# Router logits from transposed residual rows between the W_o products, the norm factor applied to the logits, and normed rows written by ScalarE

## The edit

In the new kernel PE transposes the residual rows `xr` themselves, half a row tile at a time, between and within the W_o groups; the copies into `hT` apply the gain, and the logits are formed from them. The norm factor `rstd` of a token, which is one number for each row of the logits, is applied to the logits together with the bias. ACT writes the normed rows `hn` (still permuted) for the gather, which waits for them with a semaphore of its own. Since `xr` isn't permuted, the router's weights and a copy of the gain are loaded in chunk order: one DMA for each weight tensor, in runs of 4 and 32 floats, where there was one for each layer. The overflow branch makes its own transposes of `hn`. Declarations, semaphores, counts and the sizes of `stage` and `gains` (34 columns for 18) are left out of the diff below.

```diff
...
@@ -363,7 +365,8 @@
                     load(lam_v[:, i, :, :], to_all(g), angles_in)
                 load(xr[:, :, :], x.rearrange("b (t p) d -> p (b t) d", p=P), x_loaded)
                 load(stage[0:L * KD, :], ln1_g.rearrange("l (c p) -> (l c) p", p=P), rows_in)
-                load(stage[L * KD:L * KD + L, :], subln_g, rows_in)
+                load(stage[L * KD:2 * L * KD, :], ln2_g.rearrange("l (c p) -> (l c) p", p=P), rows_in)
+                load(stage[2 * L * KD:2 * L * KD + L, :], subln_g, rows_in)
 
             def later_params():
 
@@ -378,9 +381,10 @@
             def router_params():
                 load(br[:, :, 0:G], to_all(b_router_group), late_in)
                 load(br[:, :, G:G + E], to_all(b_router_expert), late_in)
-                for i in range(L):
-                    load(w_route[:, i, :, 0:G], w_router_group[i].rearrange("(p c) n -> p c n", p=P), late_in)
-                    load(w_route[:, i, :, G:G + E], w_router_expert[i].rearrange("(p c) n -> p c n", p=P), late_in)
+                load(w_route[:, :, :, 0:G].rearrange("p l c n -> p (l c) n"),
+                     w_router_group.rearrange("l (c p) n -> p (l c) n", p=P), late_in)
+                load(w_route[:, :, :, G:G + E].rearrange("p l c n -> p (l c) n"),
+                     w_router_expert.rearrange("l (c p) n -> p (l c) n", p=P), late_in)
 
             def pair_chunk(l, p, i):
 
...
@@ -543,6 +547,7 @@
                     last.then_inc(h_hi_ready, 1)
                 act.wait_ge(params_in, 16 * PARAMS)
                 act.activation(gain2_now[:, :], gain2[:, bass.ds(l, 1), :].rearrange("p a k -> p (a k)"), ACT.Copy)
+                act.activation(route_gain[:, :], gains[:, bass.ds(l * KD + L * KD, KD)], ACT.Copy)
                 act.activation(w_fz_hi[:, :, :], w_fz[:, bass.ds(l, 1), :, :].rearrange("p a c n -> p (a c) n"),
                                ACT.Copy).then_inc(fz_w_hi, 1)
                 split_hi(1, 0, 2)
@@ -614,10 +619,14 @@
 
                 for t in range(TT):
                     act.wait_ge(hT_psum, l * 8 + 4 + 2 * t + 2)
-                    for c in range(KD // 2, KD):
+                    for c in range(4, 8 - 2 * t):
                         last = act.activation(hT[:, c, P * t:P * (t + 1)], ps[:, 2 * t + 1, P * (c % 4):P * (c % 4 + 1)],
-                                              ACT.Copy, scale=gain2_now[:, c:c + 1])
+                                              ACT.Copy, scale=route_gain[:, c:c + 1])
                     last.then_inc(hT_act, 1)
+                    act.wait_ge(rstd_ready, l * len(STATS) + NORM2 + t + 1)
+                    act.activation(hn[:, t, :].rearrange("p (k q) -> p k q", k=KD),
+                                   xr[:, t, :].rearrange("p (q k) -> p k q", k=KD), ACT.Copy,
+                                   scale=rstd[:, NORM2 + t, 0:1]).then_inc(hn2_ready, 1)
                 act.wait_ge(centred, l + 1)
                 act.activation(exp_g[:, :, :], exp_g[:, :, :], ACT.Exp)
                 act.activation(exp_x[:, :, :, :], exp_x[:, :, :, :], ACT.Exp).then_inc(route_exp, 1)
...
@@ -713,14 +722,7 @@
                 def normed(k, t):
 
                     dve.wait_ge(rstd_ready, l * len(STATS) + (k + t + 1))
-                    if k == NORM2:
-
-                        dve.tensor_scalar(hn[:, t, :].rearrange("p (k q) -> p k q", k=KD),
-                                          xr[:, t, :].rearrange("p (q k) -> p k q", k=KD), rstd[:, k + t, 0:1], None,
-                                          ALU.mult).then_inc(hn_ready, 1)
-                    else:
-                        dve.tensor_scalar(hn[:, t, :], xr[:, t, :], rstd[:, k + t, 0:1], None,
-                                          ALU.mult).then_inc(hn_ready, 1)
+                    dve.tensor_scalar(hn[:, t, :], xr[:, t, :], rstd[:, k + t, 0:1], None, ALU.mult).then_inc(hn_ready, 1)
 
                 def split_lo(n, q, quarters):
 
@@ -950,34 +952,44 @@
                     dve.wait_ge(wo_psum, l * 4 + 2 * t + h + 1)
                     xh = xr[:, t, 512 * h:512 * (h + 1)]
                     dve.scalar_tensor_tensor(out=xh, in0=ps[:, 4 + 2 * t + h, :], scalar=0.5, in1=xh, op0=ALU.mult,
+                                             op1=ALU.add).then_inc(x_ready, 1)
+
+                def transposed(t, h):
+
+                    bank, at, n = (0, 6, 2) if h else (2 * t, 0, 4)
+                    g2 = route_gain[:, at:at + n].unsqueeze(2).broadcast_to([P, n, P])
+                    dve.wait_ge(hT_psum, l * 8 + 4 + 2 * t + h + 1)
+                    dve.tensor_tensor(hT[:, at:at + n, P * t:P * (t + 1)],
+                                      ps[:, bank, 0:n * P].rearrange("p (c s) -> p c s", c=n), g2,
+                                      ALU.mult).then_inc(hT_dve, 1)
+
+                def logits(t):
+
+                    bias = br[:, bass.ds(l, 1), :].rearrange("p a n -> p (a n)")
+                    dve.wait_ge(rstd_ready, l * len(STATS) + (NORM2 + t + 1))
+                    dve.wait_ge(logits_psum, l * TT + t + 1)
+                    dve.scalar_tensor_tensor(out=lg_x[:, t].rearrange("p g e -> p (g e)"), in0=ps[:, 4 + t, G:G + E],
+                                             scalar=rstd[:, NORM2 + t, 0:1], in1=bias[:, G:G + E], op0=ALU.mult,
                                              op1=ALU.add)
-
-                def transposed(t):
-
-                    g2 = gain2[:, bass.ds(l, 1), 0:KD // 2].rearrange("p a k -> p (a k)").unsqueeze(2).broadcast_to([P, KD // 2, P])
-                    dve.wait_ge(hT_psum, l * 8 + 4 + 2 * t + 1)
-                    dve.tensor_tensor(hT[:, 0:KD // 2, P * t:P * (t + 1)],
-                                      ps[:, 2 * t, :].rearrange("p (c s) -> p c s", c=4), g2,
-                                      ALU.mult).then_inc(hT_dve, 1)
-
-                for t in range(TT):
-                    residual(t, 0)
-                    if t:
-                        transposed(t - 1)
-                    residual(t, 1)
-                    done()
-                    square_mean(NORM2, t)
-                    normed(NORM2, t)
-                transposed(TT - 1)
-
+                    dve.scalar_tensor_tensor(out=lg_g[:, t, :], in0=ps[:, 4 + t, 0:G],
+                                             scalar=rstd[:, NORM2 + t, 0:1], in1=bias[:, 0:G], op0=ALU.mult,
+                                             op1=ALU.add)
+
+                residual(0, 0)
+                residual(0, 1)
+                transposed(0, 0)
+                done()
+                square_mean(NORM2, 0)
+                residual(1, 0)
+                transposed(1, 0)
+                residual(1, 1)
+                done()
+                square_mean(NORM2, 1)
+                transposed(1, 1)
 
                 dve.wait_ge(late_in, 16 * LATE)
-                dve.wait_ge(logits_psum, l + 1)
-                for t in range(TT):
-                    bias = br[:, bass.ds(l, 1), :].rearrange("p a n -> p (a n)")
-                    dve.tensor_tensor(lg_x[:, t].rearrange("p g e -> p (g e)"), ps[:, 4 + t, G:G + E], bias[:, G:G + E],
-                                      ALU.add)
-                    dve.tensor_tensor(lg_g[:, t, :], ps[:, 4 + t, 0:G], bias[:, 0:G], ALU.add)
+                logits(0)
+                logits(1)
                 done()
 
 
@@ -1155,6 +1167,12 @@
                 most = dve.value_load(flags[0:1, 0:1], min_val=0, max_val=T)
                 before = dve.value_load(flags[0:1, 1:2], min_val=0, max_val=L)
                 with dve.If(most > CAP):
+                    dve.wait_ge(ov_hT_psum, before + 1)
+                    for b in range(4):
+                        g2 = gain2_now[:, 2 * b:2 * b + 2].unsqueeze(2).broadcast_to([P, 2, T])
+                        last = dve.tensor_tensor(hT[:, 2 * b:2 * b + 2, :],
+                                                 ps[:, b, :].rearrange("p (c s) -> p c s", c=2), g2, ALU.mult)
+                    last.then_inc(ov_hT_sb, 1)
                     with dve.Fori(0, E) as e:
                         for f in range(KF):
                             dve.wait_ge(ov_silu, before * (4 * E) + 4 * e + (f + 1))
...
@@ -1363,21 +1381,24 @@
                 for b in range(4):
                     branch(1, b)
 
-                def normed_transposes(t):
-                    pe.wait_ge(hn_ready, l * 4 + 2 + t + 1)
-                    for c in range(KD):
-                        last = nc.tensor.transpose(ps[:, 2 * t + c // 4, P * (c % 4):P * (c % 4 + 1)],
-                                                   hn[:, t, P * c:P * (c + 1)], ident[:, :])
-                        if c % 4 == 3:
-                            last.then_inc(hT_psum, 1)
-
-                def router_logits(t):
-                    pe.wait_ge(hT_act, l * 2 + t + 1)
-                    pe.wait_ge(hT_dve, l * 2 + t + 1)
-                    last = group(ps[:, 4 + t, 0:G + E],
-                                 [(hT[:, c, P * t:P * (t + 1)],
```

(63 more changed lines are left out.)

## What the kernel has to compute

```python
for l in range(DEPTH):                                   # DEPTH = 2
    ...                                                  # norm, projections, two attention branches, gates
    x = x + (g_a * ya + g_f * yf) @ w_o[l]
    h2 = rms_norm(x, ln2_g[l]).reshape(b * s, dm)        # x * rsqrt(mean(x*x) + 1e-6) * ln2_g
    y = hierarchical_moe(h2, ...)
    x = x + y.reshape(b, s, dm)

def hierarchical_moe(h, w_rg, b_rg, w_re, b_re, w_gate, w_up, w_down):
    p_group = softmax(h @ w_rg + b_rg); p_g_top, g_idx = top_k(p_group, 1)
    lg_sel = (h @ w_re + b_re)[the 8 experts of that group]
    p_exp = softmax(lg_sel); p_e_top, e_idx = top_k(p_exp, 2); p_e_top = p_e_top / sum(p_e_top)
    ...                                                  # SwiGLU of the two experts, weighted, summed
```

## Where the time went without the edit

| what | value |
|---|---|
| time of the kernel before, median of 3 | 1433.24 us (1428.33 to 1434.1) |
| the profiled execution: its own time / its span | 1428.38 us / 1426.7 us |
| busy: PE, DVE, ACT, POOL | 93%, 39%, 23%, 5% |
| DMA over the span | 326 GB/s, 463.36 MB read |
| stretch 987 to 1016 us (expert pairs): PE busy, DMA share, rate | 28.05 of 29.00 us, 1.01, 420 GB/s |
| stretch 954 to 957 us (gather of the first pair): PE clock, DMA share, rate | 0.73, 0.08, 33 GB/s |
| issue of the fourth projection chunk, after the router's parameters | from 36.44 us |

### Profiler output for the unedited kernel

One profiled execution on the slowest core, in us unless ns is written; L12 is line 12 of the kernel. 1 busy time (PEld: TensorE's weight loads), 2 busy tenths in 40 slices (PEclk: granted clock), 3 DMA queues, 4 the chain that ended last, 5 costly groups with the idle time before them and its releaser, 6 DMA issues.

```text
span 1426.7 us, 18686 instructions
## 1 busy us (share of the span) xinstructions
PE 1324.2 (93%) x7201; PEld 778.7 (55%) x7201; DVE 563.0 (39%) x1048; ACT 334.5 (23%) x518; POOL 70.9 (5%) x62
## 2 busy tenths in 40 slices
PE   4989997999999999999959999979999999999997
PEld 3878996444444444444348799954444444444442
DVE  5767774122222222222267676732222222222322
ACT  4446531111111111111144465211111111111111
POOL 1430000000000000000015200000000000000000
PEclk9999997999999999999979999979999999999999
DMA  7542449898899999999745334579979999999995
GB/s 228 182 177 73 190 182 383 347 421 352 351 422 422 422 422 422 422 422 422 322 167 180 137 119 177 228 308 421 421 283 422 422 422 422 422 422 422 423 421 223
DMA packets 88462, 465.22 MB, mean 326 GB/s; under 512 B 11075, under 2 KB 12117, under 8 KB 39253
## 3 DMA queue, kind: packets, MB, share of 16 engines
q1 hardware_dynamic: 88404, 464.43, 80.4%
HBM read 463.36 MB, written 1.05 MB: 326 GB/s over the span
## 4 chain that ended last, share of the span: by engine, by line
issue 61%; PE 31%; POOL 3%; DVE 2%; POOLq 2%; ACT 0%; DVEq 0%
PE ps L1423 16%; PE ps L1473 8%; PE ps L1181 7%; POOL rstd L503 3%; POOLq L502 2%; DVE qkT L1062 1%; PE ps L1460 1%; DVE xr L1085 1%; DVE xr L1092 0%; PE ps L1369 0%; DVE hn L718 0%; ACT hT L618 0%; ACT qkd_split L634 0%; ACT qkT L629 0%; POOLq L500 0%
## 5 line engine op out<-in xcount | busy, mean ns | idle before, releaser
L1423 PE MATMUL ps<-ring,qkd 128*64 128x512 f32 x1824 | 403.0, 594 | 0.0
L1423 PEld LDWEIGHTS ps<-ring,qkd 128*64 128x64 f32 x1824 | 128.5, 137 | 254.6 <-issue 254.6
L1473 PE MATMUL ps<-ring,qkT 128*64 128x512 f32 x992 | 219.9, 595 | 1.5 <-ACT qkT L629 1.5
L1195 PE MATMUL ps<-ring_split 128*128 128x256 f32 (+1 forms) x448 | 153.8, 343 | 1.8 <-DVE ring_split L742 1.2
L1085 DVE TENSOR_TENSOR xr<-xr,ps 128x512 f32<-128x512 f32 x120 | 77.1, 684 | 188.3 <-PE ps L1181 188.3
L1196 PE MATMUL ps<-ring_split 128*128 128x256 f32 (+1 forms) x448 | 148.3, 331 | 0.0
L1197 PE MATMUL ps<-ring_split 128*128 128x256 f32 (+1 forms) x448 | 148.1, 331 | 0.0
L1473 PEld LDWEIGHTS ps<-ring,qkT 128*64 128x64 f32 x992 | 68.5, 137 | 128.8 <-issue 125.2
L728 DVE TENSOR_TENSOR ring_split<-ring,ring_split 128x2048 fp32r<-128x2048 f32 (+1 forms) x60 | 127.5, 2144 | 5.0 <-ACT ring_split L531 5.0
L1076 DVE SCALAR_TENSOR_TENSOR qkT_split<-ps,slot_gate,qkd_split 128x512 fp32r<-128x512 f32 x64 | 48.0, 751 | 205.0 <-ACT qkd_split L634 205.0
L1181 PE MATMUL ps<-pT_split,hn 128*128 128x128 f32 x1024 | 123.6, 280 | 0.9 <-DVE pT_split L1046 0.9
(11 more groups left out here) (233 smaller groups left out, 1254.6 us busy)
## 6 DMA issues: line engine op xcount, KB each, us to landing
ring<-in_w_exp_down_dram SPq DMA_DIRECT2D x62, 2048.0 KB, 13.0
ring<-in_w_exp_gate_dram SPq DMA_DIRECT2D x58, 2048.0 KB, 15.0
ring<-in_w_exp_up_dram SPq DMA_DIRECT2D x56, 2048.0 KB, 15.0
ring<-in_w_in_dram SPq DMA_DIRECT2D x20, 2048.0 KB, 7.8
qkT<-in_w_exp_gate_dram SPq DMA_DIRECT2D x4, 2048.0 KB, 13.8
ring<-in_w_o_dram SPq DMA_DIRECT2D x4, 2048.0 KB, 8.4
vq<-in_w_exp_up_dram SPq DMA_DIRECT2D x4, 2048.0 KB, 15.3
ring<-in_w_diff_out_dram SPq DMA_DIRECT2D x2, 2048.0 KB, 7.5
```

The costliest lines, as they stand in the source:

```text
L1195: mm(out_ap, a_hi, b_hi, start=(i == 0), stop=False)
L1423: last = mm(ps[half, bank, :], a[:, half], b[e], start=(i == 0), stop=(i == len(parts) - 1))
L1473: done = mm(ps[half, 4 + h, :], hidT[:, f, half], w[:, e, c, 512 * h:512 * (h + 1)], start=(f == 0), stop=(f == KF - 1))
```

## Measured

The kernel now needs 0.72% less time.

| | kernel before | changed kernel |
|---|---|---|
| median time | 1433.63 us (1428.33 to 1434.1, 4 runs) | 1421.97 us (1421.55 to 1422.52, 4 runs) |
| ratio to the kernel before | | 0.9928, 95% interval 0.991 to 0.9946 |
| profiled execution: its own time / its span | 1428.38 / 1426.7 us | 1421.55 / 1419.8 us |

What follows compares the result with a forecast made beforehand. The prediction took a serial relay between the W_o products and first expert pair as the limit, with the expert stream behind bound by PE. Saving 9.8 us, less 1 at the start, netted -9: 1424 us, 8 in 10 between 1416 and 1431.

Steps and rivals of the forecast that it cites:

- The sum for a layer: From the last W_o product to the bias additions: 11.5 us becomes 7.0, plus about 0.4; 4.9 us saved a layer.
- delay the last W_o product by 2.4 us a layer: In the W_o products: tile 0's logits (1.87 us) and four more transposes (0.52) make the last product end 2.4 us later.
- The 4.6 us: Work left behind the last W_o product: residual, square, second-half scaling, four logit chunks and semaphores, about 4.6 us a layer.
- The 0.4 us: At the relay's end: about 0.4 us saved a layer because only one tile's bias additions are left.
- the start: At the kernel's start: router weights in 4,096 small pieces before the fourth projection chunk, and the third stage load, cost 1 us.
- the strongest way to a slower kernel: Router-weight pieces hold back projection chunks by 8 us or more, DMA lead drifts: about 1437 us; slower given 0.07.
- the normed rows ready 1 us after the factor: Behind the norm factor: rows written by ScalarE are ready about 1 us after it, long before the gather.
- 1.87 us of tile 0's logits: Inside the W_o products: tile 0's logits, placed there by the change, add 1.87 us to the last product's delay.

## Review

### Why the prediction was right, and where its steps missed

The forecast was 1424 us (1416 to 1431), faster by over 0.5%. Measured were 1421.97 us against 1433.63, a ratio of 0.9928 (0.991 to 0.9946).

**The main cause.** The relay between the last residual addition and the routing chain, during which TensorE mostly waits, fell from 11.75 and 11.78 us to 4.03 and 4.21 us in the two layers, and the W_o products ahead of it became 2.35 us longer. Net, that is 10.6 us of the two layers together, and it is the gain: what lies between the first maximum and the first one-hot matrix stayed at 5.4 us, and the rest of the two profiled executions went the other way, by 3.7 us. The ratio of the medians is worth 10.3 us. That 10.6 and 10.3 agree so closely is partly luck, since the stretches that the change doesn't touch vary by some us from one execution to another, and only one execution of each kernel was profiled.

**What shortened the relay.** The norm factor is one number for each token, so it commutes with the gain and the logits' product, and neither transposes nor logits have to wait for it. With the last transposes held back until the factor was there, and nothing else altered, the relay was 7.39 and 7.11 us, and the kernel took 1426.76 us (ratio 0.9968). So the factor's wait is 3.36 and 2.90 us of the 7.72 and 7.57 us. The larger part, 4.36 and 4.67 us, is gained with that wait still in place. The rows of the second layer say where. The last logits begin 7.38 us after the last residual addition in the kernel before, 4.70 us after it with the transposes held back, and 2.45 us after it in the changed kernel. The bias additions that read these logits begin 3.86, 1.95 and 1.30 us later still. What is out of the relay besides the wait is therefore DVE's normed row of 1.14 us between the factor and the transposes, four of eight transposes with half of the scaled copies, and half of tile 1's logits. No run separates these. With the normed rows of both tiles written by DVE, ahead of the bias additions, the relay was 5.70 and 5.71 us, 1.67 and 1.50 more than in the changed kernel, so where these rows are written counts too; but that is the price of two rows, and it can't be taken as a share of the 7.6 us.

**The clock's part.** In the kernel before, TensorE was idle for 2.56 us before tile 1's transposes, and the granted clock fell to 0.50, which is 1.2 GHz; transposes and logits took 1.92 and 3.63 us. With four matmuls nobody reads in the old kernel's two waits the clock stayed at 1.00, transposes and logits took 1.09 and 1.98 us, and the relay took 9.30 us. The lower clock was thus 2.5 us of the old relay in each layer. These 2.5 us are contained in the parts above and do not come on top of them. By the Trainium skill, "TensorE: Matmul & The Clock Gate", Part 1 on the clock gate, the array's clock is halved when the engine has been idle and comes back after sustained work; the trace agrees, with 0.50 against 1.00 for the same operations in the same place.

**The sum for a layer.** The forecast said that tile 0's logits and four transposes more would delay the last W_o product by 2.4 us a layer; measured were 2.35. It then gave 4.6 us, where the kernel before took 11.5, from that product's end to the bias additions, and 0.4 us for bias additions no longer there: 4.9 us saved a layer. Measured were 5.37 and 5.22. The 4.6 us were 3.77 and 3.95 (the last residual addition begins 0.2 us after the product's end, tile 1's bias addition 3.57 and 3.75 us after that). One reason is that the clock stayed at 0.90 to 1.00 during tile 1's last logits, which took 1.08 and 1.26 us, where the forecast left it open between 0.95 and 1.8. The 0.4 us were 0.08: from the first bias addition that waits for the logits to the first maximum it was 0.54 us in the second layer of the kernel before, and 0.46 after. The two misses partly cancel, so that the term for a layer was well sized and slightly low.

**The step that failed: the start.** The forecast gave 1 us to the router weights, said to come "now" in 4,096 small pieces, and to the third load of gain rows, and made these pieces the strongest way to a slower kernel. The start took 215.75 us instead of 215.87, within a scatter of 214.64 to 216.32 us over the seven profiles, so it shows no such cost. The pieces were there before the change as well: the rows of `w_route` in SBUF hold 4 and 32 floats of a chunk side by side, so a contiguous source was cut into the same pieces at the destination. The DMA view of 25 to 45 us has for the kernel before

```profile
DMA packets 7260, 5.49 MB, mean 274 GB/s; under 512 B 4752, under 2 KB 4752, under 8 KB 7258
```

and for the changed kernel

```profile
DMA packets 7219, 5.47 MB, mean 274 GB/s; under 512 B 4720, under 2 KB 4720, under 8 KB 7217
```

The fourth projection chunk is issued from 36.41 us, before from 36.44. Without this term the forecast would have been 1423.

**A miss on ScalarE that cost nothing.** The forecast had the normed rows ready 1 us after the factor. In the changed kernel the operation alone takes 2.13 to 2.33 us (view of its line, durations in ns, min/median/max):

```profile
L627 ACT ACTIVATE hn<-xr,rstd x4: 2132/2232/2325, 223.1 to 938.2; 128x1024 f32<-128x1024 f32 x4
```

For tile 1 of layer 2 it ends at 938.24 + 2.14 = 940.38 us, and the gather, which reads the rows, begins at 945.42, so nothing waited for it.

**What the forecast didn't have: the placement of tile 0's logits.** It counted 1.87 us of tile 0's logits as a cost of the W_o stretch and stopped there. In the kernel before they ran behind the product, where PE waited for DVE anyway. With them put back behind the last product, in PE's waits, the W_o stretch is 12.33 us instead of 14.12 and the relay 4.51 instead of 4.03 and 4.21: 2.8 us less in the two layers. The kernel took 1415.43 us, 6.5 below 1421.97; 3.5 us of the difference of the two profiles lie in stretches that this edit doesn't touch. So this part of the change costs 2.8 us, and by the same two stretches the rest earns 13.4 us.

**Why single executions differ by more than the terms.** The kernel before took anything from 1427.42 to 1434.93 us in 23 executions, and the time goes with the mean granted clock of the execution: 0.977 to 0.980 in the eight below 1429 us, 0.972 to 0.975 in the fifteen above 1431 us. The profiles of the seven kernels of this study show two long stretches that no edit touches at one of two values: layer 1's expert pairs at 470.3 to 470.5 or at 472.1 us, layer 2's front at 201.0 to 201.3 or at 202.7 to 202.8. The changed kernel's profile has both long ones, and so has that of the kernel with the last transposes held back; the other five have both short ones. In the changed kernel's last pair of layer 1 (length, busy PE, PEld, DVE, ACT, POOL, PE clock, DMA share, GB/s):

```profile
697.00:698.00 1.00, 0.44 (x4) 0.42 (x4) 0.97 (x4) 0.00 (x0) 0.00 (x0) 1.00 0.08 33
698.00:699.00 1.00, 0.24 (x5) 0.02 (x2) 0.18 (x1) 0.60 (x1) 0.00 (x0) 1.00 0.00 0
699.00:700.00 1.00, 1.00 (x4) 0.41 (x6) 0.00 (x0) 0.00 (x0) 0.00 (x0) 0.73 0.00 0
700.00:701.00 1.00, 1.00 (x4) 0.25 (x2) 0.00 (x0) 0.00 (x0) 0.00 (x0) 0.50 0.00 0
701.00:702.00 1.00, 1.00 (x4) 0.25 (x2) 0.00 (x0) 0.00 (x0) 0.00 (x0) 0.50 0.00 0
702.00:703.00 1.00, 1.00 (x6) 0.40 (x4) 0.00 (x0) 0.00 (x0) 0.00 (x0) 0.56 0.00 0
```

PE is busy for 0.44 and 0.24 us of two, then the clock is down to 0.50 for some 3 us, and 32 matmuls take 8.78 us that took 7.09 in the kernel before, where the same two waits of 0.63 and 0.76 us stood ahead of them and the clock stayed at 1.00. That is about the 1.6 us. Layer 2's front has a like loss. Cut into 20 equal slices, every one of the seven profiles shows a clock of 0.83 to 0.87 in the ninth slice or in the seventeenth, and the two long ones show it in both. What decides whether the clock falls at such a place is left open by these runs, and so is whether an edit elsewhere shifts it, and which of these falls the other executions had: only one of each kernel was profiled.

### What to carry to other kernels

A factor that is one number for each row of the result can be applied after the product; look for it wherever a statistic, a multiplication and a transpose stand in a row between two dense stretches of TensorE, and count the relay, not the operations. Before moving work from such a relay into the dense stretch ahead of it, look whether it already ran in a wait there: only what ends last in the relay is worth moving, and what ran in a wait becomes a cost. A relay in which TensorE idles also pays for the lower clock, and a few matmuls nobody reads, sized to end before the wait does, gave back 2.5 us a layer here; nine matmuls instead of four gave back 0.65.

### What the hardware showed that was not expected

- ScalarE needs 2.13 to 2.33 us for a 128x1024 copy that reads every eighth float, where DVE took 1.14 to 1.22 us for the same access, and ScalarE's 128x2048 copy of adjacent floats 1.91. By the Trainium skill, "ScalarE: Activation LUTs", What ACT_TABLE_LOAD costs, ScalarE handles one element a cycle and lane at 1.2 GHz; an estimate from that page for 1024 elements is about 1.1 us. The measurement is twice that and decides. The stride is the suspect; no run tried the copy without it.
- The same two waits of PE, 0.63 and 0.76 us in the last pair of layer 1, were followed by some 3 us at a clock of 0.50 in the changed kernel's execution and by a full clock in that of the kernel before.
- The gather itself, 32 matmuls behind the routing chain, took 6.46 us in layer 1 and 5.34 in layer 2 of the same execution, in a stretch in which the clock came back from 0.50 to 1.00.
